# First block of a Strassen MLP: one group of 384 columns in place of three of 128

## What was changed

Block 0 of pass 0 no longer has groups of its own: it goes through the seven products once over all 384 columns. ScalarE and VectorE make the operands of all three units before they enter the blocks. The counts of groups that semaphores are compared with lose their offset of two, and TensorE waits for the operands of the last unit.

```diff
@@ -1500,15 +1500,10 @@
         def groups(p, b):
-            if p == 0 and isinstance(b, int) and b == 0:
-                return [unit_cols(p, u) for u in range(len(UNITS[p]))]
             return [all_cols(p)]
 
         def group_count(p, b):
-            ahead = len(UNITS[0]) - 1
-            if p == 0 and isinstance(b, int) and b == 0:
-                return 0
-            return b + (p * BLOCKS + ahead)
+            return b + p * BLOCKS
@@ -1726,15 +1721,15 @@
             for q in range(7):
                 next(first)
                 up_weight_hi(0, 0, q)
-            whole(first)
+            for u in range(1, len(UNITS[0])):
+                whole(operands_hi(0, u))
...
                         for u, cols in enumerate(groups(p, b)):
                             k, w = group_count(p, b) + u, cols.stop - cols.start
-                            units = u + 1 < len(groups(p, b))
-                            ahead = operands_hi(p, u + 1) if units else ready(p, 1)
+                            ahead = ready(p, 1)
@@ -1772,7 +1767,7 @@
                 if is_block(b, 0):
-                    pe.wait_ge(op_lo, units_ahead(p, u if p == 0 else len(UNITS[p]) - 1) * 7 + 7)
+                    pe.wait_ge(op_lo, units_ahead(p, len(UNITS[p]) - 1) * 7 + 7)
@@ -1925,17 +1920,16 @@
             for q in range(7):
                 next(first)
                 up_weight_lo(0, 0, q)
-            whole(first)
+            for u in range(1, len(UNITS[0])):
+                whole(operands_lo(0, u))
...
                             k, w = group_count(p, b) + u, cols.stop - cols.start
-                            units = u + 1 < len(groups(p, b))
-                            ahead = operands_lo(p, u + 1) if units else ready(p, 1)
-                            if not units:
-                                add_weights(block_count(p, 1))
+                            ahead = ready(p, 1)
+                            add_weights(block_count(p, 1))
```

## The computation

```python
x = x + jnp.concatenate([h_m, o_a], axis=-1) @ w_out
x = x + jnp.square(jax.nn.relu(_rmsnorm(x, g_mlp) @ w_up)) @ w_down
x = x + jax.nn.sigmoid(_rmsnorm(x, g_ple) @ w_ple_gate) * (p @ w_ple_proj)
```

## Where the time went without the edit

| | before |
|---|---|
| median of three runs | 2807.5 us |
| profiled execution | 2807.01 us |
| its span | 2805.2 us |
| TensorE matmul (PE) busy | 2673.3 us, 95% |
| TensorE weight load (PEld) busy | 2319.0 us, 83% |
| VectorE (DVE) busy | 1894.2 us, 68% |
| ScalarE (ACT) busy | 901.0 us, 32% |
| mean granted TensorE clock | 0.967 |

### Its profile

One profiled execution on the slowest core, in us unless ns is written; L12 is line 12 of the kernel. 1 busy time (PEld: TensorE's weight loads), 2 busy tenths in 40 slices (PEclk: granted clock), 3 DMA queues, 4 the chain that ended last, 5 costly groups with the idle time before them and its releaser, 6 DMA issues. The chain is left out here.

```text
span 2805.2 us, 41720 instructions
## 1 busy us (share of the span) xinstructions
PE 2673.3 (95%) x14595; PEld 2319.0 (83%) x14595; DVE 1894.2 (68%) x3277; ACT 901.0 (32%) x2017; POOL 76.2 (3%) x169
## 2 busy tenths in 40 slices
PE   7999999799999958999999899999899999987998
PEld 6888888678787848998998798998788888876887
DVE  6766676555444535777777888888887778754443
ACT  4333333333333322222222333333322223213322
POOL 0000000000000000000000000000000000000010
PEclk9999999889999985999999999999999999998999
DMA  5121121543232232211221342221331211214220
GB/s 196 53 79 52 59 73 40 154 143 102 105 111 95 86 123 87 82 60 60 73 77 60 121 139 71 90 90 60 105 132 60 90 60 60 89 56 160 85 84 35
DMA packets 165593, 249.31 MB, mean 89 GB/s; under 512 B 12104, under 2 KB 115624, under 8 KB 165512
## 3 DMA queue, kind: packets, MB, share of 16 engines
q1 hardware_dynamic: 163160, 239.71, 25.9%
q0 software_dynamic: 2352, 8.52, 1.0%
HBM read 191.34 MB, written 56.95 MB: 89 GB/s over the span
## 5 line engine op out<-in xcount | busy, mean ns | idle before, releaser
L97 PE MATMUL f_up<-f_op_hi,f_up_hi 128*128 128x320 f32 (+3 forms) x1400 | 456.4, 326 | 34.8 <-DVE f_op_lo L1823 34.8
L99 PE MATMUL f_up<-f_op_hi,f_up_lo 128*128 128x320 f32 (+3 forms) x1400 | 456.1, 326 | 0.0
L98 PE MATMUL f_up<-f_op_lo,f_up_hi 128*128 128x320 f32 (+3 forms) x1400 | 456.0, 326 | 0.0
L97 PE MATMUL f_down<-f_down_hi,f_uT_hi 128*128 128x512 f32 x1088 | 428.8, 394 | 18.7 <-DVE f_down_lo L1855 12.9
L98 PE MATMUL f_down<-f_down_lo,f_uT_hi 128*128 128x512 f32 x1088 | 428.4, 394 | 0.0
L99 PE MATMUL f_down<-f_down_hi,f_uT_lo 128*128 128x512 f32 x1088 | 427.5, 393 | 0.0
L1878 DVE TENSOR_TENSOR f_acc<-f_acc,f_down 128x1024 f32<-128x1024 f32 (+1 forms) x272 | 331.5, 1219 | 107.6 <-PE f_down L99 105.5
L97 PEld LDWEIGHTS f_up<-f_op_hi,f_up_hi 128*128 128x128 f32 x1400 | 275.9, 197 | 37.4 <-DVE f_op_lo L1823 35.8
L1858 DVE TENSOR_TENSOR f_part<-f_part,f_up 128x320 f32<-128x320 f32 (+3 forms) x350 | 170.4, 499 | 183.9 <-PE f_up L99 176.1
L98 PEld LDWEIGHTS f_up<-f_op_lo,f_up_hi 128*128 128x128 f32 x1400 | 276.0, 197 | 1.7
L99 PEld LDWEIGHTS f_up<-f_op_hi,f_up_lo 128*128 128x128 f32 x1400 | 276.0, 197 | 0.0
(11 more groups left out here) (317 smaller groups left out, 4940.6 us busy)
## 6 DMA issues: line engine op xcount, KB each, us to landing
f_up_raw<-in_w_up SPq DMA_DIRECT2D x96, 512.0 KB, 5.3
f_down_raw<-in_w_down SPq DMA_DIRECT2D x96, 512.0 KB, 5.4
hT_hi_kept<-m_hT_hi SPq DMA_DIRECT2D x17, 512.0 KB, 5.0
hT_lo_kept<-m_hT_lo SPq DMA_DIRECT2D x17, 512.0 KB, 5.8
a_hT_hi<-hT_hi_kept SPq DMA_DIRECT2D x17, 512.0 KB, 3.7
a_hT_lo<-hT_lo_kept SPq DMA_DIRECT2D x17, 512.0 KB, 4.5
m_x<-in_x_prompt SPq DMA_DIRECT2D x16, 512.0 KB, 4.3
a_x_sum<-in_x_prompt SPq DMA_DIRECT2D x16, 512.0 KB, 6.6
```

What stands on the lines that cost most here:

```text
L97: eng.matmul(out, lh(k), rh(k), start=f, stop=False)
L98: eng.matmul(out, lh(k), rl(k), start=False, stop=False)
L99: ins = eng.matmul(out, ll(k), rh(k), start=False, stop=e)
```

## Timing with the edit

Run time went down by 1.0%.

| | before | after |
|---|---|---|
| median | 2807.32 us (4 runs, 2806.65 to 2810.59) | 2779.71 us (4 runs, 2776.45 to 2781.14) |
| ratio | | 0.9898, 95% interval 0.9881 to 0.9915 |
| profiled execution, its span | 2807.01, 2805.2 us | 2781.14, 2779.3 us |
| PE busy, matmuls | 2673.3 us, 14595 | 2632.8 us, 14427 |
| PEld busy | 2319.0 us | 2278.2 us |

The kernel became 27.6 us faster. TensorE lost the 168 matmuls of two groups.

What follows compares the result with a forecast made beforehand. TensorE was taken to bound the kernel, between early groups also VectorE's operands. Next block 28 us sooner, plus 1.3 us from the clock being up, summed to 29 us less: 2778.5 us, range 2774 to 2785.

Steps and rivals of the forecast that it cites:

- TensorE would start 13 to 16 us later, at about 1072: Start of the MLP: 22 more VectorE operations ahead of the first matmul delay TensorE by some 13 to 16 us.
- the clock would rise in the one group: Block 0's group of 384-column matmuls: clock rises to 2.4 GHz, leaving 75 matmuls at 0.173 us, 13 us.
- it would take about 3 us: Start of block 0's one group: about 3 us at the lower clock level, for nine matmuls; group 16 us together.
- the next block would start 28 us sooner: Block after block 0: starts at about 1088 in place of 1116.01, 28 us sooner.
- spare another 1.3 us of low clock: Next block: finds the clock up, where before nine of its matmuls ran at 1.2 GHz; another 1.3 us.
- the group was bound by TensorE itself: MLP's first groups: bound by TensorE's weight loads and matmuls and, between groups, VectorE's next operands; one group 16 us.
- the gain would stay to the end: Behind block 0: everything keeps its order and TensorE bounds it, so the 29 us gain should stay.
- the way to end slower: Later MLP: lower granted clock, 2% of 1,450 us, costs 29 us, longer idle 5 more; 2813; slower 2%.
- The rival at 2790 us: Block 0's one group: clock stays low, 84 matmuls at 0.32 us take 27 us, gain only 17 us; no separate chance.
- two of three groups gone: Start of the MLP: 168 matmuls with their weight loads, and the two waits between groups, go away.

Runs made afterwards that it cites:

- the kernel with operands ahead: Kernel before, three groups of 128 columns kept, all operands made ahead as in the changed kernel: 2816.28 us, ratio 1.0035 to before.
- the narrow single group: Changed kernel, each block 0 product of pass 0 run as three times twelve matmuls of 128 columns: 2816.94 us, ratio 1.0038 to before.

## Review

### Why the prediction was right, and where it was off

**The main cause.** The kernel gained 27.6 us (2807.32 to 2779.71, ratio 0.9898, interval 0.9881 to 0.9915), because the up products of the MLP's first block (block 0) run as 84 matmuls of 384 columns in place of 252 of 128 columns. With the changed kernel's products cut back into 128 columns and all else kept, block 0 took 53.82 us in place of 17.30, and the kernel 2816.94 us. These 36.5 us hold two things: fewer matmuls, and TensorE's clock. The 128-column matmuls before had run at the granted clock 0.50, which is 1.2 GHz, for all their 53.7 us; the 384-column ones ran at 2.4 GHz from 5.9 us after their start. The pauses did not keep the clock down: the block that was cut back had none and stayed at 0.50 to its end. With the clock brought up ahead by 90 extra matmuls the same narrow block took 28.19 us and the wide one 14.67. From these four times and the traces before and after, the gain up to the MLP's first store is made up so:

| term | worked out as | us |
|---|---|---|
| TensorE starts later | 42.02 - 26.93 | +15.09 |
| the two pauses are gone | 58.94 - 53.82 | -5.12 |
| 84 wide matmuls for 252 narrow ones, both at 2.4 GHz | 28.19 - 14.67 | -13.52 |
| the clock, counted after the number | (53.82 - 28.19) - (17.30 - 14.67) | -23.00 |
| next block to the store | 1390.56 to 1389.53 | -1.03 |
| sum | 1476.43 to 1448.85 | -27.58 |

How the 36.5 us split between the number of matmuls and the clock depends on which is counted first. The table counts the number at 2.4 GHz. At 1.2 GHz, as an estimate from the 0.32 us that a wide matmul took there, the 84 wide ones take 26.9 us; then the number gives 26.9 us and the clock 9.6. Only their sum belongs to the change alone.

**That TensorE would start 13 to 16 us later, at about 1072: right.** The start moved by 15.09 us. Seen from the mixer's end it lies at 1072.16 on the clock of the trace before. The 22 VectorE operations were the delay; the third unit's input added a wait of 1.40 us.

**That the clock would rise in the one group: right; that it would take about 3 us: too short.** It took 5.9 us, so 18 matmuls ran at 0.32 us in place of nine, and the group took 17.30 us in place of 16. This is the mis-sized term. It was read off a single place in the trace before, where 384-column matmuls had the clock up after 2.9 us, directly behind narrow matmuls; here the group stands behind 41 us of idle time. In the runs of this study the rise under such matmuls took 2.3 to 5.9 us. The Trainium skill, in "TensorE: Matmul & The Clock Gate", section "What's actually happening", says that "the default state is throttled, and activity releases the throttle". The wide group agrees (0.52 for 6.04 us, then 1.00). The narrow one does not, if unbroken work counts as activity: 53.82 us of it left the clock at 0.50, and here the measurement decides.

**That the next block would start 28 us sooner and spare another 1.3 us of low clock: near.** It started 26.55 us sooner and spared 1.03. Predicted in all was 29 us (29.3 by its terms), measured 27.6; of the 1.7 us between them 1.3 lie in the group itself.

**That the group was bound by TensorE itself: right.** With the clock up it took 14.67 us, 0.175 us a matmul, against 0.173 us in the sum.

**That the gain would stay to the end: right.** 27.58 us at the MLP's store and 27.6 us in the medians; and the clock was no lower later, which had been the way to end slower: from the second block to that store the mean granted clock was 0.99 both before (1390.56 us) and after (1389.53 us). The rival at 2790 us, in which the clock stays low through the wide group, did not come about; cut into 128 columns, the group behaved so.

**What the prediction didn't name.** It treated the low clock of the old groups as given and counted "two of three groups gone" and "the clock rises" in one sum. Its sum was nearly right, and an estimated 9.6 us of the gain hung on the rise: had the wide group stayed at 0.32 us a matmul, the gain would have been about 18 us. It did not ask why the narrow groups had stayed at 0.50. Their work would have been 25.6 us shorter with the clock up (53.82 to 28.19), nearly as much as the whole gain, but that needs a block without pauses and so the later start: with narrow matmuls, no pauses and the clock brought up, the kernel took 2788.73 us, 18.4 us less than the kernel before beside it (2807.12).

### What to carry to other kernels

Before work is cut into small matmuls to start an engine sooner, read the granted clock of that stretch: here a start 15 us sooner was paid for with 53.7 us at half clock. After idle time, begin with wide matmuls, or bring the clock up in the idle time with matmuls that nobody reads; in block 0 that was worth 2.6 us with wide matmuls (too little to show in the medians) and 25.6 us with narrow ones that have no pauses. Ahead of the three narrow groups with their pauses the kernel gained 7.3 us, as the clock was lost again in the first pause.

### What the runs showed of the hardware

- The two directions differ. Matmuls of 128 columns, back to back for 53.82 us, never brought the clock from 0.50 to 1.00 (two kernels), nor did three groups of 17.90 us with pauses between them; yet with the clock up at their start they kept it at 1.00 for 28.19 us.
- A pause of 2.29 us behind 9.33 us of narrow matmuls was followed by a clock of 0.50; it fell inside the pause, some 1.1 us behind the last matmul. As 28.19 us of such work without a pause kept the clock up, the pause is the likely end of it. The two runs also differ in what ran ahead of the narrow matmuls (27 extra matmuls in 9.2 us, and 90 in 23.2 us), and whether the same pause behind wide matmuls would do so was not tried.
- With the same 384-column matmuls the rise took 2.3, 2.9, 3.6 and 4.8 us behind narrow groups (the kernel with operands ahead, the kernel before, the narrow single group, the kernel before with the clock brought up first), and 5.9 us behind the 41 us of idle time in the changed kernel. The extra matmuls of 512 columns, behind 17 us of idle time, had it up after 6.0, 6.1 and 5.3 us in their three runs. Why these times differ was not tested.
- At 1.2 GHz a narrow matmul with its weight load takes 0.213 us and one of three times the width 0.32 us; at 2.4 GHz 0.112 and 0.175 us. So three narrow ones cost about twice a wide one at either level (0.64 against 0.32, 0.336 against 0.175). As an estimate from the page "TensorE: Matmul & The Clock Gate" of the Trainium skill, section "LDWEIGHTS (loading the stationary operand)", a weight load takes 128 columns / 1.2, or 107 ns. Laid end to end with a third of the wide matmul's 0.32 us this makes the 0.213 us measured at 1.2 GHz; with a third of its 0.175 us it makes 0.165 us at 2.4 GHz, where 0.112 was measured. So a load of that size, not hidden, does not explain both levels, and what bounds the narrow matmul stays open.
